# Two softmax attentions: value products with the values stationary, in pairs of heads, and one wait moved

## The chip, the cores and the metric

One core of one Trainium2 chip runs the whole program. The metric is the device time of one execution in microseconds (us); the runs of one kernel are given as a median with the lowest and highest. In this text PE is the matrix engine (PEld its weight loads), DVE the vector engine, ACT the scalar engine, POOL is GpSimd, and SP is the queue that issues the DMAs.

## The reference, cut to what matters

The program is a chain of two blocks of layers on 512 tokens of width 1024. Two of its parts are softmax attentions with 8 heads of 64 columns of values each, computed in tiles of 128 queries:

- the first (tag `dsa`, in the first layer) attends over 16 meta tokens and up to 512 tokens, with a mask of selected keys and a bias per head. It has five query tiles: tile 0 holds the 16 meta tokens, tile t the next 128 tokens, with 16 + 128 t keys. Its output is multiplied with `silu(gate)`;
- the second (tag `mla`, in the second block) is causal, with four query tiles of 128 t keys and no gate.

```python
logits = jnp.where(ok[:, None], q @ k * dh ** -0.5 + bias, NEG_INF)
p = jax.nn.softmax(logits, axis=-1)
out = p @ v                       # per head, 64 columns of values
```

What follows each attention is a projection of the 512 concatenated columns, for which the kernel wants them transposed: value columns on partitions, tokens along the row, split into a high and a low part.

## The kernel before, in words

Every engine's program is written out by hand, in its own function, and the engines meet on semaphores. All dense layers take float32 weights as a high and a low fp32r part (`wh`, `wl`) and do three products per k-step (lines 487, 491 and 494). ACT makes the high part (L460), POOL the low part (L467), SP loads the raw weights two blocks ahead.

**The attentions** are written once, as `soft_pe`, `soft_dve` and `soft_act`, and called with a `Soft` object for each. A step i is one head of one query tile (8 steps to a tile). On PE, step i is:

1. `turn(i)`: transposes of the exponentials of step i into PSUM, one matmul instruction for each 128 keys (L790), and in the first attention one for the 16 meta keys into a bank of its own (L787). It waits for exp(i), and from the second step on for `meta_out(i-1)`, the copy out of that one bank.
2. `scores(i+2)`: the score products of two heads ahead (L775); in the first attention 64 rows of the array are used. Ahead of them stand, in some steps, six matmuls whose result nobody reads (L2427).
3. `values(i-1)`: for each 128 keys one product with the transposed weights stationary (128 x 128) and 64 columns of values moving (L805); the output has the queries on partitions. A float32 product of this kind is two matmul instructions.
4. at the second step of a tile, `mixed`: four transposes (L819) of the previous tile's 512 output columns into bank 7.
5. `fill(i)`: k-steps of a dense projection, six matmuls each in the first attention. There the first eight steps have 8, 8, 4, 4, 4, 4, 2 and 2 k-steps, the next 24 steps one each, and in the widest tile every second step has one. The second attention has one k-step of three matmuls in each of its first 16 steps, and none after.

On DVE, step i is: an eviction of a finished unit of the projection, if there is one (`between`); in the second and third step of a tile's successor the product with the gate and the low part; `spread(i)`, that is the copy of the transposed meta weights from PSUM to `pt` (L871) and the reciprocal of one sum per query (L873); then `logits(i+2)`: scale, bias and maximum in two operations in the first attention (L860, L862), in one in the second (L853); then `out(i-1)`: the 64 output columns times the reciprocal (L882). On ACT it is exp(i) with the sum, and the copy of the transposed weights of step i-1 to `pt` (L930). POOL adds mask and bias for a step of the first attention once logits(i-2) are out.

An attention ends with the last head's output, `mixed`, the product with the gate (L720, or a copy, L718), the high part on ACT and the low part on DVE; the next projection waits for that.

**The second layer's first blocks** (`cq`, block C0; `ck`; `cv` in two blocks; then `cg`) follow the first layer's output projection. SP issues the loads of two constant packs (`K[1]`, `K[3]`) once that projection's last unit is done, and PE waits for both (`side_in` at 64) ahead of block C0; on PE they are first read in `rotate_pe`, ahead of the second `cv` block. C0 also waits, k-step by k-step, for the low part of the normalised input (L561, on DVE) and for its low weights; after its first unit come the sums of squares over columns (L585, L587).

## Time and profile before

| | us |
|---|---|
| median of three runs (lowest to highest) | 2676.27 (2669.82 to 2676.31) |
| the profiled execution | 2674.49 |
| its span, first to last instruction | 2672.7 |
| first attention, from its first scores on PE to its last low part on DVE | 283.7 to 432.4 |
| second attention, likewise | 1299.8 to 1363.9 |

The span is what the trace shows; the execution's own time is 1.8 us longer. PE's rows give the time from the start of a group's first matmul to the modelled end of its last one; matmuls overlap, so the pace of a group is read from the starts of two groups that follow each other. In such a row `128*64 128x256` is the stationary operand's rows and columns, then the moving operand's partitions and elements. A bracket behind a row is idle time of the engine ahead of it, with what ended it.

### The profile page before, as it was taken

How to read it: one execution, taken by the hardware profiler on the slowest of the kernel's cores; microseconds unless marked ns; L12 is line 12 of the kernel's file. 1: busy time of each engine (PE TensorE's matmuls, PEld its weight loads, DVE VectorE, ACT ScalarE, POOL GpSimd, SP SyncE). 2: the span in 40 equal slices, each digit the busy share in tenths (PEclk: the TensorE clock that was granted, in tenths of full speed). 3: DMA queues.
4: the chain of work that ended last, by engine and by line, in shares of the span. 5: the costliest groups of instructions: out<-in, count | busy, mean ns of one | idle time of the engine just before them, and what ended most of it. 6: DMA issues, size and time to landing. Idle time of an engine off the chain costs nothing.

```text
span 2672.7 us, 31906 instructions
## 1 busy us (share of the span) xinstructions
PE 2578.0 (96%) x13187; PEld 2119.2 (79%) x13187; DVE 1031.0 (39%) x1743; ACT 883.4 (33%) x1289; POOL 1075.9 (40%) x830
## 2 busy tenths in 40 slices
PE   7999998998999999999899999999999999999999
PEld 6888887886667888878778888878888788888887
DVE  3655456224455222255563121342222444431222
ACT  4433334226663222243542222332222322322221
POOL 3233143331134444443224444444444454454443
PEclk9999998999999999999999999999999999999999
DMA  4121102220022323221122323233322222323232
GB/s 129 55 73 47 66 25 72 67 77 32 24 71 92 108 91 99 87 81 58 56 64 82 106 94 97 79 105 100 95 95 91 99 95 95 95 95 95 95 95 79
DMA packets 215851, 217.78 MB, mean 81 GB/s; under 512 B 10599, under 2 KB 213090, under 8 KB 215706
## 3 DMA queue, kind: packets, MB, share of 16 engines
q1 hardware_dynamic: 215504, 215.68, 25.4%
q8 instruction: 105, 1.72, 0.3%
q14 instruction: 40, 0.33, 0.0%
q10 hardware_dynamic: 202, 0.06, 0.0%
HBM read 213.60 MB, written 2.12 MB: 81 GB/s over the span
## 4 chain that ended last, share of the span: by engine, by line
PE 88%; DVE 5%; ACT 3%; POOL 1%; issue 1%; DMA 1%; ACTq 0%; DVEq 0%; SPq 0%
PE ps L491 67%; PE ps L487 8%; PE ps L494 3%; PE ps L805 2%; PE ps L775 2%; POOL wl L467 1%; ACT wh L460 1%; PE ps L790 1%; PE ps L2427 1%; PE ps L2036 1%; PE ps L2000 1%; DVE score L1585 1%; DVE top L1584 1%; PE ps L1481 0%; PE ps L1980 0%
## 5 line engine op out<-in xcount | busy, mean ns | idle before, releaser
L467 POOL TENSOR_TENSOR wl<-raw,wh 128x512 fp32r<-128x512 f32 x794 | 1046.9, 1349 | 1521.8 <-ACT wh L460 1521.8
L491 PE MATMUL ps<-NH,wh 128*128 128x512 f32 (+1 forms) x1824 | 722.0, 396 | 21.7 <-POOL wl L467 11.3
L491 PE MATMUL ps<-NL,wh 128*128 128x512 f32 (+1 forms) x1824 | 716.8, 393 | 0.0
L491 PE MATMUL ps<-NH,wl 128*128 128x512 f32 (+1 forms) x1824 | 715.8, 392 | 0.0
L460 ACT ACTIVATE wh<-raw 128x2048 fp32r<-128x2048 f32 (+4 forms) x219 | 380.6, 1738 | 490.1 <-PE ps L491 431.5
L491 PEld LDWEIGHTS ps<-NH,wh 128*128 128x128 f32 (+1 forms) x1824 | 345.7, 190 | 104.2 <-POOL wl L467 14.4
L491 PEld LDWEIGHTS ps<-NL,wh 128*128 128x128 f32 (+1 forms) x1824 | 345.3, 189 | 74.8 <-issue 1.7
L491 PEld LDWEIGHTS ps<-NH,wl 128*128 128x128 f32 (+1 forms) x1824 | 345.4, 189 | 73.9
L491 PE MATMUL ps<-GH,wl 128*128 128x512 f32 x832 | 332.9, 400 | 0.0
L491 PE MATMUL ps<-GH,wh 128*128 128x512 f32 x832 | 329.7, 396 | 2.3 <-DVE GL L729 2.3
L491 PE MATMUL ps<-GL,wh 128*128 128x512 f32 x832 | 329.4, 396 | 0.0
L997 DVE SCALAR_TENSOR_TENSOR H<-ps,H 128x512 f32<-128x512 f32 x96 | 66.3, 691 | 341.9 <-PE ps L491 341.9
L491 PEld LDWEIGHTS ps<-GL,wh 128*128 128x128 f32 x832 | 157.1, 189 | 39.8
L491 PEld LDWEIGHTS ps<-GH,wh 128*128 128x128 f32 x832 | 157.3, 189 | 39.1 <-issue 2.6
L491 PEld LDWEIGHTS ps<-GH,wl 128*128 128x128 f32 x832 | 157.0, 189 | 36.5
L964 ACT ACTIVATE GH<-tmp 128x512 fp32r<-128x512 f32 x88 | 55.7, 633 | 374.8 <-DVE tmp L990 374.8
L960 ACT ACTIVATE sg<-sg 128x512 f32<-128x512 f32 x88 | 55.7, 633 | 316.9 <-DVE sg L981 316.9
L981 DVE TENSOR_TENSOR sg<-ps,rstd 128x512 f32<-128x512 f32 x66 | 45.6, 691 | 236.8 <-PE ps L491 236.7
L987 DVE TENSOR_TENSOR tmp<-ps,rstd 128x512 f32<-128x512 f32 x66 | 45.6, 691 | 211.9 <-PE ps L491 211.9
L487 PE MATMUL ps<-NH,wh 128*128 128x264 f32 (+1 forms) x448 | 97.0, 298 | 7.1 <-ACT aqT L1605 4.0
L992 DVE TENSOR_TENSOR GL<-tmp,GH 128x512 fp32r<-128x512 f32 x88 | 73.3, 833 | 61.5 <-ACT GH L964 61.5
L494 PE MATMUL ps<-wh,NH 128*128 128x256 f32 (+1 forms) x320 | 91.6, 286 | 2.1 <-ACT bv L1614 2.1
(391 smaller groups left out, 3014.1 us busy)
## 6 DMA issues: line engine op xcount, KB each, us to landing
raw<-in_ffn_w_gate SPq DMA_DIRECT2D x44, 1024.0 KB, 5.4
raw<-in_ffn_w_up SPq DMA_DIRECT2D x44, 1024.0 KB, 5.3
raw<-in_ffn_w_down SPq DMA_DIRECT2D x32, 1024.0 KB, 5.0
raw<-in_w_in_ab SPq DMA_DIRECT2D x16, 1024.0 KB, 5.5
raw<-in_w_in_cd SPq DMA_DIRECT2D x14, 1024.0 KB, 5.0
raw<-in_ffn_w_down SPq DMA_DIRECT2D x16, 768.0 KB, 4.3
raw<-in_c_w_in SPq DMA_DIRECT2D x12, 1024.0 KB, 5.1
raw<-in_w_out_ab SPq DMA_DIRECT2D x8, 512.0 KB, 3.5
```

Source lines behind the costliest of these rows:

```text
L460: nc.scalar.activation(wh[:, b % 2, 0:k, 0:w], raw[:, b % 2, 0:k, 0:w], ACT.Copy).then_inc(S("weights_high"), 1)
L467: ins = nc.gpsimd.tensor_tensor(wl[:, b % 2, ks, 0:w], raw[:, b % 2, ks, 0:w], wh[:, b % 2, ks, 0:w].bitcast(F32), ALU.subtract)
L487: last = nc.tensor.matmul(ps[0:m1 - m0, bank + h, 0:T // 2], w[:, s, k, m0:m1], x(k)[:, h * (T // 2):(h + 1) * (T // 2)], start=start, sto ...
L491: last = nc.tensor.matmul(ps[0:m1 - m0, bank, 0:SEQ], w[:, s, k, m0:m1], x(k), start=start, stop=stop)
L494: last = nc.tensor.matmul(ps[0:n_tok, bank, 0:total], x(k)[:, c0:c0 + n_tok], w[:, s, k, 0:total], start=start, stop=stop)
L775: last = nc.tensor.matmul(ps[0:n, A.score_at[i % len(A.score_at)] + x, 0:w], A.q(h, c0, n), A.k(h, x * w, w), start=True, stop=True)
L805: last = nc.tensor.matmul(ps[0:n, A.value_at[i % len(A.value_at)], 256:256 + HD], A.pt[:, i % 2, a0:a0 + n], A.v(kt, h), start=(x == 0), s ...
L960: nc.scalar.activation(sg[:, i, :], sg[:, i, :], ACT.Silu).then_inc(S("gate_silu"), 1)
L964: nc.scalar.activation(GH[:, 2 * p_ + i, :], tmp[:, i, 0:SEQ], ACT.Copy).then_inc(S("hidden_high"), 1)
L981: nc.vector.tensor_tensor(sg[:, i, :], ps[:, bank_of(u + i), :], r, ALU.mult).then_inc(S("evac_dve"), 1)
L992: nc.vector.tensor_tensor(GL[:, 2 * p_ + i, :], tmp[:, i, 0:SEQ], GH[:, 2 * p_ + i, :].bitcast(F32), ALU.subtract).then_inc(S("hidden_low" ...
L997: nc.vector.scalar_tensor_tensor(out=H[:, m, META:T], in0=ps[:, bank_of(u), :], scalar=0.5, in1=H[:, m, META:T], op0=ALU.mult, op1=ALU.add ...
```

## The change

In both attentions the value products are turned round. For a pair of heads and each 128 keys there are now two products that stand next to each other: 64 columns of values stationary, 128 columns of transposed weights moving, the first head's output on partitions 0 to 63 and the second's on 64 to 127. They run at every second step, for the two heads before. The output is then already transposed, in one of two banks a tile, and `mixed` is gone.

The division by the sums, which was per query on partitions, moves with it. `invert` takes the reciprocals of a tile's eight sums, each repeated 64 times, as one operation with 512 elements a partition; `spread` on PE, at the second step of the next tile, multiplies them with the identity (a plain float32 product, two matmul instructions each, where `mixed` had transposes of one) to have them transposed, in a bank that the attention uses otherwise too: the meta bank in the first, the first bank of `turn` in the second. `weigh` multiplies that with the gate (or copies it), and `gated` multiplies the value products with it. `turn` at a tile's third step waits for `weigh`.

On DVE the order within a step becomes: `invert` (first step of a tile), `between`, `logits(i+2)`, then `meta_out(i)`; the per-head `out` and the per-head reciprocals are gone. The transposed weights have four buffers in place of two (`pt`, `mpt`), the first tile of the first attention keeps its own (`pt_first`); the new `pt` is cleared at step 7, between other work. PE's wait for the constants moves from ahead of C0 to ahead of `rotate_pe`.

The core of the diff (unchanged waits and the constructor's renamed fields left out):

```diff
+            self.spread_at = self.meta_at if meta else self.turn_at[0]
+
+        def probs(self, i):
+            return pt_first[:, i % 2, :] if i < self.skip else self.pt[:, i % 4, :]
+
+        def probs_free(self, i):
+            return i - 1 if i < self.skip else i - 3
...
+            if i % HEADS == 2 and i > HEADS:
+                pe.wait_ge(S(tg + "_weighed"), i // HEADS)
...
         def values(i):
+
             t, h = A.steps[i]
             c0, n = token_tile(t)
-            if i >= A.skip:
-                pe.wait_ge(S(tg + "_turned_out"), i + 1 - A.skip)
+            ti, p_ = i // HEADS, h // 2
+            if i + 1 >= A.skip:
+                pe.wait_ge(S(tg + "_turned_out"), i + 2 - A.skip)
             if A.meta:
-                pe.wait_ge(S(tg + "_meta_out"), i + 1)
-            if i >= len(A.value_at):
-                pe.wait_ge(S(tg + "_values_out"), i + 1 - len(A.value_at))
+                pe.wait_ge(S(tg + "_meta_out"), i + 2)
+            if h == 0 and ti >= 2:
+                pe.wait_ge(S(tg + "_gated"), ti - 1)
             kts = ([0] if A.meta else []) + list(range(1, t + 1))
             for x, kt in enumerate(kts):
                 a0 = 4 * P if kt == 0 else (kt - 1) * P
-                last = nc.tensor.matmul(ps[0:n, A.value_at[i % len(A.value_at)], 256:256 + HD], A.pt[:, i % 2, a0:a0 + n], A.v(kt, h),
-                                        start=(x == 0), stop=(x == len(kts) - 1))
-            last.then_inc(S(tg + "_values"), 1)
-
-        def mixed(ti):
-            t = A.tiles[ti]
-            c0, n = token_tile(t)
-            i = HEADS * ti + HEADS - 1
-            pe.wait_ge(S(tg + "_values_out"), i + 1)
-            if A.mix_at in A.score_at:
-                pe.wait_ge(S(tg + "_logits"), min(i + 2, N))
-            if A.own_mix and ti:
-                pe.wait_ge(S(tg + "_gated"), ti)
-            for q in range(4):
-                last = nc.tensor.transpose(ps[:, A.mix_at, q * P:q * P + n], A.rows_of(ti)[0:n, q * P:(q + 1) * P], ident[0:n, 0:n])
-            last.then_inc(S(tg + "_turned"), 1)
-        for i in range(A.ahead):
-            scores(i)
+                for y in range(2):
+                    last = nc.tensor.matmul(ps[y * HD:(y + 1) * HD, A.out_at[ti % 2], p_ * P:p_ * P + n], A.v(kt, h + y), A.probs(i + y)[:, a0:a0 + n],
+                                            start=(x == 0), stop=(x == len(kts) - 1))
+                    if x == len(kts) - 1:
+                        last.then_inc(S(tg + "_values"), 1)
+
+        def spread(ti):
+
+            c0, n = A.tail_slots(ti)
+            last_step = min(HEADS * ti + 9, N - 1)
+            pe.wait_ge(S(tg + "_recip"), ti + 1)
+            if A.meta:
+                pe.wait_ge(S(tg + "_meta_out"), last_step + 1)
+            else:
+                pe.wait_ge(S(tg + "_turned_out"), N if ti == len(A.tiles) - 1 else last_step)
+            for p_ in range(4):
+                last = nc.tensor.matmul(ps[:, A.spread_at, p_ * P:p_ * P + n], A.factors[0:n, p_ * P:(p_ + 1) * P], ident[0:n, 0:n], start=True, stop=True)
+            last.then_inc(S(tg + "_spread"), 1)
+        scores(0)
+        scores(1)
         for i in range(N):
-            if A.ahead == 1 and i + 1 < N:
-                scores(i + 1)
             turn(i)
-            if A.ahead == 2 and i + 2 < N:
+            if i + 2 < N:
                 scores(i + 2)
-            if i >= 1:
-                values(i - 1)
-                if i % HEADS == (1 if A.own_mix else 0) and i > 1:
-                    mixed(i // HEADS - 1)
+            if i % 2 == 0 and i:
+                values(i - 2)
+            if i % HEADS == 1 and i > HEADS:
+                spread(i // HEADS - 1)
             if A.fill:
                 A.fill(i)
-        values(N - 1)
-        mixed(len(A.tiles) - 1)
+        spread(len(A.tiles) - 1)
+        values(N - 2)
 
...
-        def spread(i):
+        def meta_out(i):
             t, h = A.steps[i]
             c0, n = token_tile(t)
-            if A.meta:
-                dve.wait_ge(S(tg + "_probs_turned"), i + 1)
-                if i >= 2:
-                    dve.wait_ge(S(tg + "_values"), i - 1)
-                nc.vector.tensor_copy(A.pt[0:META, i % 2, 4 * P:4 * P + n], ps[0:META, A.meta_at, 0:n]).then_inc(S(tg + "_meta_out"), 1)
-            dve.wait_ge(S(tg + "_exp"), i + 1)
-            step(dve, nc.vector.reciprocal(A.mx[0:n, 2 + i % 4, :], A.mx[0:n, 2 + i % 4, :]))
-
-        def out(i):
-            t, h = A.steps[i]
-            c0, n = token_tile(t)
-            ti = i // HEADS
-            dve.wait_ge(S(tg + "_values"), i + 1)
-            if ti >= 2 and h == 0:
-                dve.wait_ge(S(tg + "_turned"), ti - 1)
-            nc.vector.tensor_scalar(A.rows_of(ti)[0:n, h * HD:(h + 1) * HD], ps[0:n, A.value_at[i % len(A.value_at)], 256:256 + HD],
-                                    A.mx[0:n, 2 + i % 4, :], None, ALU.mult).then_inc(S(tg + "_values_out"), 1)
-        for i in range(A.ahead):
-            logits(i)
+            dve.wait_ge(S(tg + "_probs_turned"), i + 1)
+            if A.probs_free(i) > 0:
+                dve.wait_ge(S(tg + "_values"), A.probs_free(i))
+            nc.vector.tensor_copy(A.probs(i)[0:META, 4 * P:4 * P + n], ps[0:META, A.meta_at, 0:n]).then_inc(S(tg + "_meta_out"), 1)
+
+        def invert(ti):
+            c0, n = A.tail_slots(ti)
+            dve.wait_ge(S(tg + "_exp"), HEADS * ti + HEADS)
+            r = A.mx[0:n, A.sums(ti):A.sums(ti) + HEADS, :].broadcast_to([n, HEADS, HD])
+            nc.vector.reciprocal(A.factors[0:n, :].rearrange("p (h e) -> p h e", h=HEADS), r).then_inc(S(tg + "_recip"), 1)
+
+        def weigh(ti):
+
+            c0, n = A.tail_slots(ti)
+            dve.wait_ge(S(tg + "_spread"), ti + 1)
+            w4 = A.weighed[:, 0:4 * n].rearrange("p (q c) -> p q c", q=4)
+            s4 = ps[:, A.spread_at, :].rearrange("p (q c) -> p q c", q=4)[:, :, 0:n]
+            if A.gate is None:
+                ins = nc.vector.tensor_copy(w4, s4)
+            else:
+                A.gate_ready(dve)
+                ins = nc.vector.tensor_tensor(w4, s4, A.gate[:, :, c0:c0 + n], ALU.mult)
+            ins.then_inc(S(tg + "_weighed"), 1)
+
+        def gated(ti):
+            c0, n = A.tail_slots(ti)
+            dve.wait_ge(S(tg + "_weighed"), ti + 1)
+            dve.wait_ge(S(tg + "_values"), HEADS * ti + HEADS)
+            if ti >= 2:
+                dve.wait_ge(S(tg + "_mix_low"), ti - 1)
+            w4 = A.weighed[:, 0:4 * n].rearrange("p (q c) -> p q c", q=4)
+            s4 = ps[:, A.out_at[ti % 2], :].rearrange("p (q c) -> p q c", q=4)[:, :, 0:n]
+            t4 = tmp[:, ti % 2, 0:4 * n].rearrange("p (q c) -> p q c", q=4)
+            nc.vector.tensor_tensor(t4, s4, w4, ALU.mult).then_inc(S(tg + "_gated"), 1)
+        logits(0)
+        logits(1)
         for i in range(N):
-            if A.ahead == 1 and i + 1 < N:
-                logits(i + 1)
+            ti = i // HEADS - 1
+            if ti >= 0 and i % HEADS == 0:
+                invert(ti)
             if A.between:
                 A.between(dve, i)
-            ti = i // HEADS - 1
-            if A.own_mix and ti >= 0 and i % HEADS == 2:
-                if A.gate_ready:
-                    A.gate_ready(dve)
-                gate_mul(dve, tg, ti, ps[:, A.mix_at, :], A.gate, A.tiles[ti], A.off)
-            if A.own_mix and ti >= 0 and i % HEADS == 3:
+            if i + 2 < N:
+                logits(i + 2)
+            if A.meta:
+                meta_out(i)
+            if ti >= 0 and i % HEADS == 1:
+                weigh(ti)
+                gated(ti)
+            if ti >= 0 and i % HEADS == 3:
                 gate_low(dve, tg, ti, A.tile0, A.tiles[ti], A.off)
-            spread(i)
-            if A.ahead == 2 and i + 2 < N:
-                logits(i + 2)
-            if i >= 1:
-                out(i - 1)
-                if not A.own_mix and i % HEADS == 0:
-                    gate_dve(dve, tg, ti, ps[:, A.mix_at, :], A.gate, A.tile0, A.tiles[ti], A.off)
-        out(N - 1)
         ti = len(A.tiles) - 1
-        gate_dve(dve, tg, ti, ps[:, A.mix_at, :], A.gate, A.tile0, A.tiles[ti], A.off)
+        invert(ti)
+        weigh(ti)
+        gated(ti)
+        gate_low(dve, tg, ti, A.tile0, A.tiles[ti], A.off)
 
...
-            if i >= 4:
-                act.wait_ge(S(tg + "_values_out"), i - 3)
+            if ti >= 2 and h == 0:
+                act.wait_ge(S(tg + "_recip"), ti - 1)
             w = A.width(t)
+            x = A.sums(ti) + h
             nc.scalar.activation(A.lg[0:n, i % 2, 0:w], A.lg[0:n, i % 2, 0:w], ACT.Exp, bias=A.mx[0:n, i % 2, :], scale=-1.0 if A.negated else 1.0,
-                                 accum_out=A.mx[0:n, 2 + i % 4, :]).then_inc(S(tg + "_exp"), 1)
+                                 accum_out=A.mx[0:n, x, :]).then_inc(S(tg + "_exp"), 1)
 
         def turned(i):
...
+        if eng is dve_e[0] and i == 7:
+            eng.wait_ge(S("unit_done"), BLOCKS[ag[-1][0]].unit0 + ag[-1][1] + 1)
+            step(eng, nc.vector.memset(pt[:, :, 4 * P:5 * P], 0.0))
...
-        pe.wait_ge(S("side_in"), 64)
         n1, l1 = (lambda m: NH1[:, m, :]), (lambda m: NL1[:, m, :])
         nx, lx = (lambda m: NH1[:, m, META:T]), (lambda m: NL1[:, m, META:T])
         for b in range(C0, FIRST["dq0"]):
             if b == FIRST["cv"] + 1:
+                pe.wait_ge(S("side_in"), 64)
                 rotate_pe(pe)
```

## Rows read from the trace of the kernel before

**Rows 1.** Page: busy us (share of span) and instructions, each engine.

```profile
PE 2578.0 (96%) x13187; PEld 2119.2 (79%) x13187; DVE 1031.0 (39%) x1743; ACT 883.4 (33%) x1289; POOL 1075.9 (40%) x830
```

**Rows 2.** Timeline, PE, 357-358.7: start us, us, engine, line, operation [idle before].

```profile
357.05 0.88 PE L805 MATMUL ps<-av,pt 128*128 128x64 f32 x6
358.55 0.27 PE L787 MATMUL ps<-K,lg 128*16 128x128 f32 x1
```

**Rows 3.** Timeline, DVE, the same stretch, same columns.

```profile
357.21 0.50 DVE L860 SCALAR_TENSOR_TENSOR lg<-ps,rq,bm_first 128x272 f32<-128x272 f32 x1 [1.10 <-issue]
357.75 0.44 DVE L862 TENSOR_REDUCE mx<-lg 128x1 f32<-128x272 f32 x1
```

**Rows 4.** DVE groups by form, 283-431 us: count | busy us, mean ns.

```profile
L871 DVE COPY pt<-ps 16x128 f32<-16x128 f32 x32 | 8.8, 276 | 10.6 <-PE ps L790 10.5
L860 DVE SCALAR_TENSOR_TENSOR lg<-ps,rq,bm 128x528 f32<-128x528 f32 x8 | 6.1, 767 | 9.0 <-issue 6.0 <-DVE mx L873 3.0
L862 DVE TENSOR_REDUCE mx<-lg 128x1 f32<-128x528 f32 x8 | 5.6, 703 | 0.3
```

**Rows 5.** Timeline, PE, 411.4 to 415.4: two heads of the widest tile.

```profile
411.57 0.27 PE L787 MATMUL ps<-K,lg 128*16 128x128 f32 x1
414.01 1.33 PE L805 MATMUL ps<-av,pt 128*128 128x64 f32 x10
415.18 0.27 PE L787 MATMUL ps<-K,lg 128*16 128x128 f32 x1
```

**Rows 6.** Instructions of line 618: min/median/max ns, first and last start.

```profile
L618 DVE RECIPROCAL rstd<-rstd x8: 3352/3352/3410, 51.4 to 2307.2; 128x512 f32<-128x512 f32 x6, 128x528 f32<-128x528 f32 x2
```

**Rows 7.** Timeline, ends of both attentions: PE, then DVE.

```profile
425.22 0.27 PE L787 MATMUL ps<-K,lg 128*16 128x128 f32 x1
...
430.37 0.69 DVE L720 TENSOR_TENSOR tmp<-ps,agT 128x512 f32<-128x512 f32 x1 [1.21 <-PE ps L819]
...
1356.98 0.61 PE L790 MATMUL ps<-K,mlg 128*128 128x128 f32 x4
...
1361.83 0.69 DVE L718 COPY tmp<-ps 128x512 f32<-128x512 f32 x1 [1.12 <-PE ps L819]
```

**Rows 8.** Timeline, PE, 348 to 352: a tile's first step.

```profile
348.47 0.27 PE L787 MATMUL ps<-K,lg 128*16 128x128 f32 x1
351.55 0.27 PE L787 MATMUL ps<-K,lg 128*16 128x128 f32 x1
```

**Rows 9.** Timeline, PE, 774 to 778: the stick-breaking layer's value products.

```profile
774.21 3.38 PE L2036 MATMUL ps<-weight,dv 16*64 16x512 f32 x20
777.51 0.50 PE L491 MATMUL ps<-MHs,wh 128*128 128x512 f32 x1
```

**Rows 10.** Timeline, PE, 1341.4 to 1347: the second attention, a tile's first steps.

```profile
1341.52 0.78 PE L805 MATMUL ps<-kvtok,mpt 128*128 128x64 f32 x6
1344.50 1.02 PE L775 MATMUL ps<-ktT,qtT 96*128 96x512 f32 x2
1345.36 1.00 PE L805 MATMUL ps<-kvtok,mpt 128*128 128x64 f32 x8
1346.64 0.60 PE L790 MATMUL ps<-K,mlg 128*128 128x128 f32 x4
```

**Rows 11.** DVE groups by form, 1299 to 1364 us: the widest logits.

```profile
L853 DVE CUSTOM_DVE_ANT_0 mlg<-ps,K,qroot 128x512 f32<-128x512 f32 x8 | 6.0, 751 | 6.9 <-PE ps L775 4.8 <-DVE mmx L873 2.1
```

**Rows 12.** Timeline, around the first block of the second layer: PE, DVE, POOL.

```profile
463.80 0.80 PE L491 MATMUL ps<-NH,wh 128*128 128x512 f32 x1 [6.14 <-DMA K<-in_const]
472.38 1.19 PE L585 MATMUL ps<-K,rstd 128*16 128x1 f32 x10
...
462.06 1.76 DVE L561 SCALAR_TENSOR_TENSOR NL<-H,gain,NH 128x528 fp32r<-128x528 f32 x1
...
453.90 5.97 POOL L467 TENSOR_TENSOR wl<-raw,wh 128x512 fp32r<-128x512 f32 x4 [3.64 <-ACT wh L460]
```

**Rows 13.** Windows: PE, PEld, DVE, ACT, POOL busy (x), clock, DMA share, GB/s.

```profile
463.80:470.00 6.20, 6.20 (x15) 4.85 (x16) 1.72 (x2) 0.00 (x0) 2.86 (x2) 0.50 0.56 184
```

More of the change, by code:

```diff
@@ L739, in program, with __init__, sums, tail_slots @@
     class Soft:
-        def __init__(self, tag, tiles, q, k, v, width, scale, bias, off, lg, pt, oa, mx, gate, tile0, meta, banks, fill=None, between=None,
-                     oa_first=None, gate_ready=None, spare=None, one_bank=False, ahead=1, negated=False):
+        def __init__(self, tag, tiles, q, k, v, width, scale, bias, off, lg, pt, weighed, factors, mx, gate, tile0, meta, banks, fill=None, between=None,
+                     gate_ready=None, spare=None, one_bank=False, negated=False):
             self.tag, self.tiles, self.q, self.k, self.v = tag, tiles, q, k, v
             self.width, self.scale, self.bias, self.off, self.lg, self.pt = width, scale, bias, off, lg, pt
-            self.oa, self.mx, self.gate, self.tile0, self.meta = oa, mx, gate, tile0, meta
-            self.score_at, self.turn_at, self.meta_at, self.value_at, self.mix_at = banks
-            self.fill, self.between = fill, between
-            self.oa_first, self.gate_ready, self.spare, self.one_bank = oa_first, gate_ready, spare, one_bank
-            self.ahead, self.negated = ahead, negated
-            self.own_mix = self.mix_at not in self.score_at and self.mix_at != self.meta_at
+            self.weighed, self.factors, self.mx, self.gate, self.tile0, self.meta = weighed, factors, mx, gate, tile0, meta
+            self.score_at, self.turn_at, self.meta_at, self.out_at = banks
+            self.fill, self.between, self.gate_ready, self.spare = fill, between, gate_ready, spare
+            self.one_bank, self.negated = one_bank, negated
             self.skip = HEADS * meta
             self.steps = [(t, h) for t in tiles for h in range(HEADS)]
-        def rows_of(self, ti):
-            return self.oa_first if ti == 0 and self.oa_first is not None else self.oa[:, ti % 2, :]
+            self.spread_at = self.meta_at if meta else self.turn_at[0]
[3 more added lines that the diff above has]
+            return i - 1 if i < self.skip else i - 3
+        def sums(self, ti):
+            return 2 + HEADS * (ti % 2)
+        def tail_slots(self, ti):
+            c0, n = token_tile(self.tiles[ti])
+            return c0 - self.off, n
     def soft_pe(pe, A, ready):
@@ L769, in scores @@
                 pe.wait_ge(S(tg + "_logits"), i + 1 - len(A.score_at))
-            if i % HEADS == 2 and i > HEADS and A.mix_at in A.score_at:
-                pe.wait_ge(S(tg + "_gated"), i // HEADS)
             if A.spare:
@@ L855, in logits @@
                 return
-            if A.one_bank:
-                o, z = A.lg[0:n, i % 2, 0:w], ps[0:n, s0, 0:w]
-            else:
-                o, z, b = halves(A.lg[0:n, i % 2, 0:w], w), ps[0:n, s0:s0 + 2, 0:w // 2], halves(b, w)
+            o, z, b = halves(A.lg[0:n, i % 2, 0:w], w), ps[0:n, s0:s0 + 2, 0:w // 2], halves(b, w)
             nc.vector.scalar_tensor_tensor(out=o, in0=z, scalar=A.scale(t, n, h), in1=b, op0=ALU.mult, op1=ALU.add).then_inc(S(tg + "_logits"), 1)
@@ L936, in soft_act @@
                 A.between(act, i)
-            if i % HEADS == (2 if A.own_mix else 0) and i > 2:
+            if i % HEADS == 2 and i > 2:
                 gate_act(act, tg, i // HEADS - 1, A.tile0, A.tiles[i // HEADS - 1], A.off)
@@ L1038, in program @@
                lambda kt, h: kvtok[:, kt - 1, h * P + HD:(h + 1) * P], lambda t: P * t, lambda t, n, h: qroot[0:n, t - 1, h:h + 1],
[L1039 to L1040 removed]
+               lambda dve, i, t, h, n, w: const("causal", SEQ - P * t, w), META, mlg, mpt, mweighed, mfactors, mmx, None, 4, False, ((0, 1), (4, 6), None, (5, 7)),
+               None, mla_between, one_bank=True, negated=True)
     def second_sp(sp):
@@ L1440, in program @@
                lambda kt, h: av[:, kt, h * HD:(h + 1) * HD],
-               lambda t: META + P * t, lambda t, n, h: rq[0:n, t:t + 1], None, 0, lg, pt, oa, mx, agT, 0, True, ((0,), (2,), 3, (4,), 7),
-               None, dsa_between, oa_meta, lambda e: e.wait_ge(S("gate_silu"), 8), ahead=2)
+               lambda t: META + P * t, lambda t, n, h: rq[0:n, t:t + 1], None, 0, lg, pt, weighed, factors, mx, agT, 0, True, ((0,), (2,), 3, (4, 7)),
+               None, dsa_between, lambda e: e.wait_ge(S("gate_silu"), 8))
     def units_of(name):
@@ L2333, in _ @@
             pass
-        step(dve, nc.vector.memset(pt[:, :, 4 * P:5 * P], 0.0))
+        step(dve, nc.vector.memset(pt_first[:, :, 4 * P:5 * P], 0.0))
         soft_dve(dve, dsa, lambda e: e.wait_ge(S("strip_out"), HEADS))
```

25 lines of the change are left out of this document (13 added, 12 removed).

## The prediction

> **What bounds the kernel now.** I read the page's first part, then the timeline of one plain step of the first attention on PE and on DVE, then the places where the change adds something. The page says that PE is busy 96% of the span and no other engine over 40% besides its own weight loads [rows 1]. That is a mean over stages, so it says little of what happens when an attention step loses PE work; the timeline does. The profiled execution took 2674.49 us (span 2672.7 and 1.8 around it), 1.8 under the median of the runs shown (2676.27); the sum is made against 2674.5. A measurement of this kernel tells some 0.3%, 8.0 us, from no change.
>
> A plain step of tile 2 (width 272): from the start of the value products to the next head's transposes are 1.50 us, with no idle bracket [rows 2]. Six value matmuls take about 0.69 of it (0.107 to 0.115 each), the filler of the output projection 0.81. Beside it DVE starts the logits of two heads ahead 0.16 after the value products start, because the scores end there: 0.50, then 0.44 for the maximum, with 0.04 between [rows 3]. The small copy of the meta transposes (0.28) [rows 4] stands ahead of the logits in DVE's order now, so PE never waits for logits before it may transpose the next head. In the widest tile logits and maximum take 0.77 and 0.70 [rows 4], and every second step has no filler: value products to next transposes 1.17 [rows 5].
>
> **The change, part by part.** *Meta copy behind the logits (first attention).* soft_dve now issues logits(i+2), then meta_out(i). turn(i+1) needs meta_out(i), the bank being single. So after the scores end, the next transposes wait 0.16 + 0.50 + 0.04 + 0.44 + 0.04 + 0.28, and some 0.05 for the semaphore: 1.51 at tile 2; 0.77 and 0.70 in place of 0.50 and 0.44 give 2.04 at tile 4, and 128 columns are worth 0.27. The cover is what PE does meanwhile. On odd steps that is now only the filler, 0.81, as values moved to even steps: at tile 2 1.51 against 1.50 before, nothing won; tiles 1 and 3 come out alike (1.25 against about 1.28, 1.78 against 1.73). The last two steps of tiles 1 to 3 wait for the next, wider tile: 6 x 0.25 = +1.5. In tile 4 the odd step had 1.17: 2 x 0.87 = +1.7. On even steps PE sets the pace: value pair and filler, priced below, 0.64 + 0.2 + 0.81 = 1.65, +0.15 on nine steps, +1.4. Together +4.6 (2 to 8, by the semaphore and the switch).
>
> *The reciprocals.* Removed are one-element reciprocals, hidden; added is one of 512 elements per tile. The rows have that form elsewhere: 3.35 us, not the 0.69 of other 128x512 operations [rows 6, 7]. It stands first in DVE's step 8(t+1), ahead of an eviction of the filler, the logits and the meta copy. The first step of tile 2 took 3.08 [rows 8]. After: reciprocal to 3.34, eviction 0.69 and 0.04 to 4.07, logits, maximum, copy and semaphore (0.04 + 0.98 + 0.04 + 0.28 + 0.05) to 5.46: +2.4. Four tiles: +9.6 (7 if the start is earlier by half a step's slack, 12 if GpSimd slows DVE).
>
> *Spread and weigh.* Four transposes of one matmul instruction become four fp32 products of two: 8 x 0.107 = 0.86 for 0.43. spread(t) also waits for the meta copy, so wait and spread no longer overlap: tile 2's second step had 0.69 + 0.43 + 0.81 = 1.93 behind the scores, and gets 1.51 + 0.05 + 0.86 + 0.81 = 3.23, +1.3; three such +3.9. The next turn waits for weigh (0.69 and two semaphores, 0.8), which the filler covers. In tile 4 that step has no filler: 2.04 + 0.05 + 0.86 + 0.8 = 3.75 against 1.17 + 0.43: +2.2. Together +6.1 (5 to 7).
>
> *Value pairs.* Products with 64 columns stationary in two halves of the array stand in the stick-breaking layer: 20 instructions, ten pairs, 2 x (512 + 512 + 384 + 256 + 128) = 3584 columns a half, in 3.30 us [rows 9]. One score matmul of 512 columns takes 0.43 [rows 10], so 3584 columns take 3.01: the halves run side by side, and 0.29 is left for entering and leaving. A pair pass of 128 columns is 0.107 against two of today's at 0.107 (eight value matmuls and four transposes in 1.28 us [rows 10]): half of the value time goes. Entering and leaving costs 0.2 of extra per pair (between 0 and the 0.29; the first attention changes row form today already). The Trainium skill, TensorEngine Tiling (Array Packing), Key Properties, says that a change of tiling mode drains TensorE; the 0.29 agrees. Were the switch free, nine even steps and nine pairs below would be 0.2 shorter each and the sum 3.6 lower, 2692.
>
> *Second attention.* It has no meta copy. Off the tile starts it is PE-bound, and pairs win 2 x 0.107 x tile less 0.2: about 0, 0.1, 0.4, 0.6, three pairs each: -3 (-4 to -2). At a tile's start: from scores of the step before (1341.52) to the third step's transposes (1346.64) were 5.12 [rows 10]. After, DVE runs logits 0.1 + 0.75 + 0.12 [rows 11], reciprocal 3.39, two more logits 2 x 0.87, weigh 0.73: 6.85, and turn waits for weigh: +1.8; the other two starts have narrower logits and an eviction more: three +5.7 (4 to 7).
>
> *Ends.* In the first attention the last head's transposes to the gate product took 430.37 - 425.22 = 5.15 [rows 7]. After: eviction and meta copy to 1.2, reciprocal to 4.6, spread 0.86, value pair 1.07 + 0.2, 6.75: +1.6, or +3.5 if PE, idle 4 us, comes back at half clock; I take +2.7. In the second, 1361.83 - 1356.98 = 4.85 [rows 7] becomes 3.4 + 0.86 + 1.06 = 5.4, +0.5 (full clock) to +2.3; I take +1.5.
>
> *At nothing.* The head outputs and small reciprocals that DVE loses were behind nothing that PE waits for. The first tile's steps have two to eight filler k-steps of 0.81 each, more than its 1.25; they also cover the moved memset of pt at step 7 (without that cover some 0.7, as other operations of that size). exp's new wait, for the reciprocal two tiles back, is long met. Behind weigh in DVE's queue stand gated and the next logits, whose scores end only after the turn that waits for weigh and the keep-busy matmuls, 2.44 us from turn to scores in the step of [rows 5]; gated's 0.69 fits.
>
> *The constant's wait.* PE sat idle 6.14 us before the second layer's first block, until a constant landed that PE first reads ahead of the layer's fourth block; the block's sums came at 472.38 [rows 12]. Without that wait the block starts when its low weights are ready, 453.90 + 5.97 = 459.87; its last k-step needs the low part of DVE at 462.06 + 1.76 = 463.82 [rows 12]. It ran its first fifteen matmuls in 6.20 us at the 1.2 GHz level [rows 13], 0.41 each, so 24 take 5.2 at 2.4 GHz: sums at 465.6 (the DVE sum of squares follows the low part by 1.78), a gain of 6.8; at 1.2 GHz 470, a gain of 2.2. The idle stretch shrinks from 6.1 to 2.2, so I take 6. Late next: nothing; the constants landed by 463.8, and DVE, which waits for them too, does so after the sums.
>
> **Sum.** +4.6 + 9.6 + 6.1 + 2.7 (first attention) - 3 + 5.7 + 1.5 (second) - 6 = +21.2: 2674.5 + 21.2 = 2696.
>
> **Rivals.** *PE alone paces the attentions* (the other side). Pairs save 0.23, 0.44, 0.66, 0.87 four times in the first attention (8.8) and 4.4 in the second, spreads give back 3.4, the wait 6: -15.8, 2659. For it: PE at 96%. Against: it decides by whether the meta copy is ready within the 0.81 of filler after the scores; the rows say 1.51. Chance 0.07.
> *A broadcast reciprocal is cheap*, 0.7 like other 128x512 operations: first steps +0.8 for +9.6, ends 0 for 4.2, second attention's starts 3 for 5.7: 2680. Against it [rows 6]. Chance 0.06.
> *The copy waits only in tile 4, or starts run ahead more than I think*: half of the losses, 2668 to 2682. Chance 0.07.
> *The clock falls in the stalls.* After 6.14 us of idle PE the granted clock was 0.50 and fifteen matmuls took 6.20 us [rows 13], 3.1 lost. Tile starts now leave PE idle some 2.4 of 5.5 us; four of them would add 12, seven 20: 2705 to 2716. The Trainium skill, TensorE: Matmul & The Clock Gate, What's actually happening, says that an idle TensorE is put back to half rate; the row agrees. Chance 0.18.
> *Forecast*: the terms' bounds added give 2684 to 2710, chance 0.62.
>
> **Numbers.** Predicted 2696. The range takes the forecast's own bounds down to its edge with the milder case and up into the clock case: 2682 to 2712. Faster (under 2668.2): PE alone and a sliver of the milder case, 0.08. Same: cheap reciprocal and part of the milder case, 0.08. Slower 0.84.
>
> **What would show it.** In the profile after: line 2036-like value pairs starting a few ns apart, half of today's value time; five and four 128x512 reciprocals of about 3.35 us in the attentions; PE's transposes (turn) released by DVE's copy to pt, 1.5 to 2 us after the scores; tile starts of some 5.5 us; PE idle about 4 us at the first attention's end; no wait for a constant at the second layer's first block, and its sums about 8 us after the block before ends in place of 15. The prediction is wrong if turn is released by exp as today, if the reciprocals are under 1 us, or if the clock stays at 1.2 GHz through much of the attentions.

## The result, and the profile after

The changed kernel takes 2705.41 us (median of 5 runs, 2701.62 to 2706.38) against 2675.91 for the kernel before (5 runs, 2669.82 to 2676.31): a ratio of 1.0113, 95% interval 1.0099 to 1.0127. Predicted were 2696 and a range of 2682 to 2712. Its profiled execution has a span of 2704.6, that is 31.9 more than before; the stages below are told from these two executions.

The page's first part, busy us of each engine, says as little after as before [rows 1]:

```profile
PE 2580.3 (95%) x13223; PEld 2110.4 (78%) x13223; DVE 1041.5 (39%) x1618; ACT 884.9 (33%) x1289; POOL 1075.6 (40%) x830
```

**Where the 31.9 lie.** The first attention, from its first scores to the low part of its last gate, went from 148.78 to 177.84: +29.1. The second went from 64.13 to 70.26: +6.1. Between them the constant's wait gave 5.1 back. The index stage ahead of the first attention, which the change does not touch, came out 3.8 longer at a lower clock; the rest adds to -2.0. The first attention's parts, each step taken from its first transpose to the next step's (us, summed):

| steps | before | after |
|---|---|---|
| 0 to 7, filler-bound | 39.41 | 38.76 |
| four first steps of a tile (8, 16, 24, 32) | 12.11 | 19.61 |
| four second steps (9, 17, 25, 33) | 14.68 | 23.18 |
| plain steps of tiles 1 to 3, even | 27.81 | 29.27 |
| plain steps of tiles 1 to 3, odd | 28.54 | 28.49 |
| plain steps of tile 4 (34 to 38) | 17.34 | 25.79 |
| last step to the end | 7.22 | 11.03 |

**A plain odd step.** Timeline of PE and then of DVE in the changed kernel, a step of tile 2 (start us, us, engine, line, operation, idle before and its releaser); it answers to [rows 2, 3]:

```profile
369.38 0.73 PE L784 MATMUL ps<-akT,aqT 64*128 64x136 f32 x4
370.04 0.51 PE L489 MATMUL ps<-MH,wh 128*128 128x264 f32 x2
...
371.45 0.27 PE L798 MATMUL ps<-K,lg 128*16 128x128 f32 x1 [0.42 <-DVE pt L880]
```

```profile
370.15 0.50 DVE L870 SCALAR_TENSOR_TENSOR lg<-ps,rq,bm_first 128x272 f32<-128x272 f32 x1 [2.29 <-PE ps L784]
370.68 0.43 DVE L872 TENSOR_REDUCE mx<-lg 128x1 f32<-128x272 f32 x1
371.04 0.27 DVE L880 COPY pt<-ps 16x128 f32<-16x128 f32 x1
```

The value products are gone from this step, and yet it is hardly shorter (3.21 for 3.31): logits, maximum and meta copy run one behind the other on DVE, and PE, done with the filler, waits 0.42 for the copy. From the end of the scores (370.11) to the next transposes are 1.34.

**A tile's first and second steps.** PE and DVE around the first step of tile 2, and PE in the second [rows 8]:

```profile
356.39 0.66 PE L819 MATMUL ps<-pt,av 128*64 128x128 f32 x8
358.40 0.48 PE L489 MATMUL ps<-MH,wh 128*128 128x264 f32 x2 [1.36 <-DVE H L1445]
...
359.46 0.27 PE L798 MATMUL ps<-K,lg 128*16 128x128 f32 x1
...
362.68 1.13 PE L834 MATMUL ps<-K,factors 128*128 128x128 f32 x8 [1.34 <-DVE pt L880]
...
364.79 0.27 PE L798 MATMUL ps<-K,lg 128*16 128x128 f32 x1 [0.26 <-DVE weighed L898]
```

```profile
354.36 3.33 DVE L886 RECIPROCAL factors<-mx 128x512 f32<-128x512 f32 x1
357.62 0.63 DVE L1445 TENSOR_TENSOR H<-ps,H 128x528 f32<-128x528 f32 x1
```

The reciprocal holds DVE for 3.33. What PE waits for first is not the copy but the filler's bank, which DVE has not yet evicted (1.36 idle). In the second step the products that spread the factors wait 1.34 for the copy, and behind the filler the third step's transposes wait 0.26 for `weigh`.

**A value pair.** PE, an even step of tile 2; the pairs answer to [rows 9]:

```profile
366.59 0.88 PE L819 MATMUL ps<-pt,av 128*64 128x128 f32 x12
367.40 0.51 PE L489 MATMUL ps<-MH,wh 128*128 128x264 f32 x2
```

Twelve instructions in six pairs, the two of a pair starting 7 ns apart, in 0.81 to the filler; one head's six of 64 columns took 0.69.

**The reciprocals** are where they were expected, answering to [rows 6] (min/median/max ns):

```profile
L886 DVE RECIPROCAL factors<-mx x5: 3329/3330/3330, 327.3 to 455.3; 128x512 f32<-128x512 f32 x4, 16x512 f32<-16x512 f32 x1
L886 DVE RECIPROCAL mfactors<-mmx x4: 3348/3348/3353, 1339.5 to 1386.5; 128x512 f32<-128x512 f32 x4
```

**The widest tile's clock.** Windows from step 32's first transpose into step 36 (busy us of PE, PEld, DVE, ACT, POOL; granted clock; DMA share; GB/s):

```profile
416.06:426.00 9.94, 6.42 (x47) 4.86 (x48) 6.90 (x8) 2.56 (x6) 2.72 (x3) 1.00 0.01 2
426.00:436.20 10.20, 9.22 (x47) 7.33 (x48) 3.04 (x5) 2.66 (x6) 1.50 (x2) 0.52 0.00 0
436.20:439.70 3.50, 2.37 (x13) 1.75 (x11) 1.06 (x2) 0.60 (x1) 0.24 (x1) 0.94 0.00 0
439.70:446.50 6.80, 6.05 (x31) 4.53 (x32) 3.27 (x6) 2.25 (x5) 1.06 (x1) 0.52 0.01 2
```

PE was busy 6.42 of 9.94 us; then the clock stood at 0.52, its 1.2 GHz level (half clock below), for 10.2 us, and again for 6.8. Steps 34 and 36, at that level, took 7.03 and 6.75 for 3.68 and 3.67 before.

**The end of the first attention** (PE, DVE), answering to [rows 7]:

```profile
458.70 2.08 PE L834 MATMUL ps<-K,factors 128*128 128x128 f32 x8 [3.70 <-DVE factors L886]
460.70 1.55 PE L819 MATMUL ps<-pt,av 128*64 128x128 f32 x12
```

```profile
455.31 3.33 DVE L886 RECIPROCAL factors<-mx 128x512 f32<-128x512 f32 x1
460.81 0.69 DVE L898 TENSOR_TENSOR weighed<-ps,agT 128x512 f32<-128x512 f32 x1 [2.17 <-PE ps L834]
```

PE idles 3.70 for the reciprocal and comes back at half clock: 2.08 for the eight products that took 1.13 above.

**A start in the second attention** (DVE, PE), answering to [rows 10]:

```profile
1371.70 3.35 DVE L886 RECIPROCAL mfactors<-mmx 128x512 f32<-128x512 f32 x1
...
1375.11 1.16 PE L834 MATMUL ps<-K,mfactors 128*128 128x128 f32 x8 [0.56 <-DVE mfactors L886]
```

That step went from 2.59 to 4.11. The last step and the end of that attention (from 1386.57) went from 6.93 to 9.58, in part at half clock (window):

```profile
1386.00:1399.00 13.00, 7.68 (x42) 6.03 (x38) 5.43 (x4) 2.22 (x5) 0.00 (x0) 0.61 0.00 0
```

**The block behind the constant** (PE; DVE; windows), answering to [rows 12, 13]:

```profile
493.69 0.50 PE L493 MATMUL ps<-NH,wh 128*128 128x512 f32 x1 [2.27 <-POOL wl L469]
...
501.04 1.19 PE L587 MATMUL ps<-K,rstd 128*16 128x1 f32 x10
...
495.83 1.77 DVE L563 SCALAR_TENSOR_TENSOR NL<-H,gain,NH 128x528 fp32r<-128x528 f32 x1
...
494.30:497.70 3.40, 3.40 (x10) 2.67 (x9) 3.40 (x3) 1.58 (x2) 3.40 (x3) 0.55 1.04 375
```

The idle stretch is 2.27 in place of 6.14 and ends on the low weights; the sums come 9.6 after the block before ends (491.43), for 14.7. Between the two PE rows no idle time stands: the sums wait for PE's own 24 matmuls, and seven of these ran at half clock, 0.43 from start to start in place of 0.235, some 1.5 us in all with the two at its edges.

### The profile page after: what moved, and what is told of

Read it like the earlier page. It is cut to its first block, busy times and chain, and to the rows that moved or that the text cites. A ratio compares the mean times of both kernels' runs of the same rounds, so it can differ in the third digit from the quotient of the medians.

```text
span 2704.6 us, 31713 instructions
## 1 busy us (share of the span) xinstructions
PE 2580.3 (95%) x13223; PEld 2110.4 (78%) x13223; DVE 1041.5 (39%) x1618; ACT 884.9 (33%) x1289; POOL 1075.6 (40%) x830
## 4 chain that ended last, share of the span: by engine, by line
PE 75%; DVE 4%; ACT 2%; POOL 2%; issue 1%; DVEq 0%; ACTq 0%
PE ps L493 65%; PE ps L496 2%; PE ps L489 2%; POOL wl L469 2%; ACT wh L462 1%; PE ps L784 1%; PE ps L819 1%; PE ps L2066 1%; PE ps L2030 1%; PE ps L2010 1%; PE ps L801 0%; DVE rstd L570 0%; DVE both L569 0%; DVE NL L563 0%; DVE rstd L620 0%
## 5 line engine op out<-in xcount | busy, mean ns | idle before, releaser
L489 PE MATMUL ps<-NL,wh 128*128 128x264 f32 (+1 forms) x448 | 93.7, 292 | 0.0
```

The lines of the kernel that those rows point to most:

```text
L489: last = nc.tensor.matmul(ps[0:m1 - m0, bank + h, 0:T // 2], w[:, s, k, m0:m1], x(k)[:, h * (T // 2):(h + 1) * (T // 2)], start=start, sto ...
```

## The experiments

Ratios stand against the kernel before, timed beside each kernel on the same chip.

| kernel | median us | before | ratio (95% interval) |
|---|---|---|---|
| after | 2705.41 | 2675.91 | 1.0113 (1.0099 to 1.0127) |
| 1 after, copy first | 2677.2 | 2670.33 | 1.0033 (1.0014 to 1.0052) |
| 2 after, short reciprocal | 2682.79 | 2670.33 | 1.0052 (1.0040 to 1.0064) |
| 3 after, both | 2662.61 | 2670.33 | 0.9976 (0.9965 to 0.9987) |
| 4 before, wait moved | 2668.72 | 2670.33 | 0.9996 (0.9987 to 1.0005) |
| 5 after, keep-busy | 2691.42 | 2674.63 | 1.0075 (1.0061 to 1.0090) |
| 6 before, copy behind | 2675.01 | 2674.63 | 1.0009 (1.0000 to 1.0019) |
| 7 both, wait back | 2668.61 | 2674.63 | 0.9981 (0.9972 to 0.9990) |
| 8 both, values first | 2661.1 | 2674.63 | 0.9958 (0.9944 to 0.9972) |

The parts of the first attention in the profiled executions, in us as in the first table:

| steps | before | after | 1 | 2 | 3 | 5 | 6 | 8 |
|---|---|---|---|---|---|---|---|---|
| first | 12.11 | 19.61 | 20.56 | 12.76 | 12.53 | 19.58 | 12.75 | 12.55 |
| second | 14.68 | 23.18 | 20.43 | 23.12 | 15.99 | 22.61 | 15.01 | 15.94 |
| even | 27.81 | 29.27 | 31.76 | 30.38 | 29.08 | 31.23 | 28.35 | 29.05 |
| odd | 28.54 | 28.49 | 22.51 | 28.52 | 22.48 | 29.62 | 29.07 | 22.50 |
| tile 4 | 17.34 | 25.79 | 19.02 | 23.39 | 15.85 | 19.10 | 18.55 | 15.84 |
| end | 7.22 | 11.03 | 10.45 | 8.59 | 8.83 | 9.01 | 6.77 | 6.76 |

Some of these sums hold steps at half clock that ran at full clock in other columns: steps 24 to 26 and tile 4 in 1, step 10 and tile 4 in 2, steps 10 and 11 in 5, step 25 in after, 2 and 5, and the end in before, after, 1, 2 and 3.

**1. The copy ahead of the logits.**

```diff
+            if A.meta:
+                meta_out(i)
             if i + 2 < N:
                 logits(i + 2)
-            if A.meta:
-                meta_out(i)
```

> After's kernel with one edit: in the first attention DVE issues the meta copy of step i ahead of the logits of step i+2, as the kernel before does. Theory (the queue order on DVE sets the pace of the plain and the second steps): plain odd steps lose their wait for the copy and fall to what PE has to do, 3.21 to about 2.6 us in tile 2 and 3.08 to about 2.2 in tile 3; second steps lose 1.0 to 1.5 us each; first steps and the second attention stay as they are; with tile 4's stalls the half clock of that tile goes too. Together 17 to 25 us less than after, 2680 to 2688. Rival (PE's own work, the switches of form and the doubled spread, is what got longer): within 3 us of after's 2705.

Some 21 us less than after (0.0080 of 2675). The odd step that answers to the one above, PE's rows:

```profile
372.30 0.51 PE L489 MATMUL ps<-MH,wh 128*128 128x264 f32 x2
...
373.14 0.27 PE L798 MATMUL ps<-K,lg 128*16 128x128 f32 x1
```

The transposes follow the filler with no idle bracket: 2.64 (from 370.50) in place of 3.21. The nine odd plain steps of tiles 1 to 3 lost 6.0 us, and tile 4 lost 6.8. First steps stay long, as expected. The expectation that tile 4's half clock goes too did not hold in this execution: steps 24 to 26 ran partly at half clock, and so did steps 33 and 34, with 7.21 and 6.97 (4.92 and 3.80 in kernel 3). So the second steps lost 2.7, where 4 to 6 were expected. Windows:

```profile
378.00:396.00 18.00, 15.79 (x83) 13.07 (x83) 10.14 (x15) 4.64 (x12) 4.12 (x4) 0.62 0.00 1
416.00:440.00 24.00, 22.80 (x134) 17.71 (x134) 11.00 (x19) 7.18 (x16) 5.00 (x4) 0.72 0.00 1
```

Both stretches begin at or just behind a wait for the eviction that the reciprocal delays: PE idles 2.21 before 382.68 and 1.93 before 415.01.

Its twelve runs spread from 2670.1 to 2701.3, and the mean granted clock of each goes with it: 0.989 gave 2670.1, 0.986 gave 2676.6, 0.975 gave 2701.3. The stalls that the reciprocals leave are the likely reason that the clock falls further in some executions; kernel 3, which has neither the late copy nor the long reciprocal, spread from 2658.3 to 2668.1 over seven runs.

**2. The reciprocal of eight sums.**

```diff
-            r = A.mx[...].broadcast_to([n, HEADS, HD])
-            nc.vector.reciprocal(A.factors[...], r)
+            r = A.mx[...]
+            step(dve, nc.vector.reciprocal(r, r))
+            nc.vector.tensor_copy(A.factors[...], r.broadcast_to([n, HEADS, HD]))
```

> After's kernel with one edit in both attentions: the reciprocal is taken of the 8 sums of a row (in place), and a copy then spreads the 8 results over 512 columns. Theory (the 3.35 us of the 512-element reciprocal are what the tile starts and ends wait for): first steps fall by 1.1 to 1.8 us each (5.9 in all), the end of each attention by 2.6, the starts of the second attention by some 3.5 in all: 14 us less than after, 2686 to 2695. The plain steps stay as in after. Rival (behind the reciprocal the eviction, the logits and the meta copy would hold PE as long): under 5 us, 2700 or more.

Some 16 us less than after (0.0061). Groups of the two new lines (min/median/max ns):

```profile
L886 DVE RECIPROCAL mx<-mx x5: 180/181/183, 322.2 to 442.5; 128x8 f32<-128x8 f32 x4, 16x8 f32<-16x8 f32 x1
```

```profile
L887 DVE COPY factors<-mx x5: 415/459/1367, 322.5 to 442.7; 128x512 f32<-128x512 f32 x4, 16x512 f32<-16x512 f32 x1
```

0.18 and 0.46 in place of 3.33. First steps fell by 6.9, the end by 2.4, the second attention from 70.26 to 62.48, where 3.3 of the 7.8 was half clock in after's execution (kernel 5, with the same long reciprocals there and at full clock, took 66.97). Odd and second steps stayed long, as they do where the copy stands behind the logits.

**3. Both.** The diffs of 1 and 2 together.

> After's kernel with the edits of both other runs: meta copy ahead of the logits, and the reciprocal of 8 sums with a copy. Theory (two separate causes, so that their gains add, and nothing else lost time): 2660 to 2668, faster than the kernel before, near the 2659 that the prediction gave for PE alone setting the pace. Rival (switching forms of the array and the products that spread the factors cost more than the pairs save): 2676 or more, with PE busy and not waiting in the attentions.

The gains add: 21 + 16, and 37 measured (0.0137). The kernel is now faster than before, by 0.24%, so the change of form and the doubled spread cost less than the pairs save. The step table says what is left of them: second steps +1.3 and even steps +1.3 against before, first steps +0.4, all plain steps together -6.3, and the end +1.6, in part at half clock.

**4. The constant's wait alone.**

```diff
-        pe.wait_ge(S("side_in"), 64)
...
             if b == FIRST["cv"] + 1:
+                pe.wait_ge(S("side_in"), 64)
                 rotate_pe(pe)
```

> The kernel before with one edit: PE's wait for the constant stands ahead of the layer's fourth block and not at its first. Theory: the sums of the first block come 5 to 6 us sooner and nothing behind them takes it back: 2670 (2668 to 2672). Rival (the time is lost again at a later wait or by a clock that stays lower): within 1.5 us of before's 2676.

The profiled execution shows the gain where it was expected, PE's rows:

```profile
459.90 0.79 PE L491 MATMUL ps<-NH,wh 128*128 128x512 f32 x1 [2.26 <-POOL wl L467]
...
467.19 1.19 PE L585 MATMUL ps<-K,rstd 128*16 128x1 f32 x10
```

467.19 against 472.38 [rows 12], with the stages ahead ending within 0.1 of each other. The medians do not: 1 us faster, between 3.5 faster and 1.3 slower. The expectation failed; run 7 bears on the reason.

**5. Extra matmuls in tile 4's waits of the changed kernel.**

```diff
+        def keep_busy(i, count):
+            if count:
+                pe.wait_ge(S("dsa_gated"), 3 if i == 33 else 4)
+            for x in range(count):
+                nc.tensor.matmul(ps[:, 4 if i == 33 else 7, 0:T // 2],
+                                 MH[:, 4 + x % 4, 0:P], MH[:, 5, 0:T // 2], start=True, stop=True)
...
+            if A.meta:
+                keep_busy(i, {33: 6, 35: 12, 37: 12, 39: 24}.get(i, 0))
```

(and 12 ahead of step 33's spread)

> After's kernel with extra matmuls whose results nobody reads, in a bank that is free, in the waits of the first attention's widest tile: 12 ahead of the factors' products of step 33, 6 behind them, 12 in steps 35 and 37, 24 ahead of the end's products (some 0.12 us each, inside waits of 2 us). Theory (some 8 of the 13.4 us that this tile lost come from the half clock, which follows the idle PE): the tile falls from 38.2 us to about 30 with its clock at 1.0, the time to 2694 to 2699. Rival (the clock falls for something else, or the extra matmuls stand in the way of the transposes): 2704 or more.

Some 10 us less than after (0.0038), with more work, and no other change than the waits for the free bank. Windows of the same tile:

```profile
410.00:420.00 10.00, 7.41 (x56) 5.70 (x55) 7.03 (x8) 2.85 (x8) 2.60 (x2) 1.00 0.01 2
420.00:430.00 10.00, 9.51 (x76) 7.82 (x75) 4.70 (x8) 3.16 (x7) 2.63 (x2) 1.00 0.00 0
430.00:440.00 10.00, 9.80 (x74) 7.83 (x72) 4.33 (x7) 3.45 (x7) 1.31 (x1) 1.00 0.01 2
```

Clock 1.00 throughout; steps 34 and 36 took 3.80 each, the tile 31.0 for 38.2, and the end 9.0 for 11.0. The granted clock of the five runs is 0.983 to 0.988, of after's five 0.979 to 0.981. The clock rival's mechanism is shown: idle PE in the waits, then 1.2 GHz. By the Trainium skill, TensorE: Matmul & The Clock Gate, What's actually happening, it is activity that TensorE's rate follows; the run agrees. The second attention, which the edit leaves alone, ran at full clock in this execution.

**6. The kernel before with after's order on DVE.**

```diff
-            spread(i)
             if A.ahead == 2 and i + 2 < N:
                 logits(i + 2)
+            spread(i)
```

> The kernel before with one edit: DVE issues the meta copy (and the small reciprocal behind it) after the logits of two heads ahead, in after's order, while the value products stay one head at a time. Theory (the wait for the copy is as long as in after, but the value products of every step, 0.69 us in tile 2, cover what the filler does not): plain steps of tiles 1 to 3 within 0.1 us of before; the widest tile's steps without filler lose 0.87 each; 0 to 4 us slower than before. Rival (the order alone costs what putting it back gave, 22 us): 15 us slower or more.

2.4 us slower (0 to 5). Steps 18 to 21, in tile 2, are still 3.31 to a hundredth; in tile 4 the plain steps without filler lose 0.8. PE's rows there:

```profile
414.96 1.33 PE L805 MATMUL ps<-av,pt 128*128 128x64 f32 x10
416.91 0.27 PE L787 MATMUL ps<-K,lg 128*16 128x128 f32 x1 [0.61 <-DVE pt L871]
```

So the order alone costs next to nothing: what made it dear in the plain steps is that the pairs took the value products, its cover, out of every second step. In the second steps it is the new products that wait for the copy; from kernel 2 to kernel 3 these four steps fell by 7.1, of which a part is half clock in kernel 2's step 25.

**7. Both repairs, the wait put back.** The diff of 4 in reverse, on kernel 3.

> The kernel with both repairs (meta copy first, reciprocal of 8 sums), and PE's wait for the constant put back to the first block of the second layer. Theory (the wait costs what the traces with and without it showed, sums 5 us later): 4 to 6 us more than the kernel with both repairs beside it. Rival (half clock in that block was bad luck of the profiled run, and most executions lose only the part at full clock, as the 1.6 us of the run that moved the wait alone suggest): 1 to 3 us more.

1.3 us more than kernel 3 by the ratios, each with an interval of some 3 us either way; the expectation was 4 to 6, its rival's 1 to 3. PE's rows:

```profile
462.83 0.79 PE L493 MATMUL ps<-NH,wh 128*128 128x512 f32 x1 [5.01 <-DMA K<-in_const]
470.70 1.19 PE L587 MATMUL ps<-K,rstd 128*16 128x1 f32 x10
```

From the end of the block before (457.83) the sums now start at 12.9; in kernel 3 (462.57 - 452.99) at 9.6, as in all seven executions profiled without the wait (9.55 to 9.62). That is 3.3, not 5. Kernel 6, whose wait is in place too, shows 13.0. Here the constant landed 1.1 earlier than in before's profiled execution and fewer matmuls ran at half clock, which is also there without the wait. So the 5 us belonged to one execution; 3.3 is what two others show, and the medians, 1.1 and 1.3, cannot tell 3.3 from nothing. Kernel 7 is still 0.19% faster than before, so the pairs with both repairs win without the moved wait.

**8. Both repairs, the last value pair first.**

```diff
-        spread(len(A.tiles) - 1)
         values(N - 2)
+        spread(len(A.tiles) - 1)
```

> The kernel with both repairs, and at the end of each attention the last value pair issued ahead of the products that spread the factors. Theory (PE waits there for the reciprocal and its copy, and the pair fits into that wait): the first attention's end 8.8 to about 6.8 us, the second's 5.8 to about 4.8; 2 to 3 us less than the kernel with both repairs. Rival (the products then start behind a pair that runs at half clock, and the weights come later): within 1 us.

The best version: 0.42% faster than before, 4.8 us under kernel 3 by the ratios (the intervals overlap), 2.9 by the spans, of which the two attentions show some 1.6. PE and DVE at the first attention's end:

```profile
420.15 1.31 PE L819 MATMUL ps<-pt,av 128*64 128x128 f32 x20 [0.81 <-ACT pt L958]
421.39 1.16 PE L834 MATMUL ps<-K,factors 128*128 128x128 f32 x8
```

```profile
419.80 1.44 DVE L887 COPY factors<-mx 128x512 f32<-128x512 f32 x1
422.58 0.69 DVE L899 TENSOR_TENSOR weighed<-ps,agT 128x512 f32<-128x512 f32 x1 [1.35 <-PE ps L834]
```

The products that spread the factors in kernel 3, at the end of the first attention and of the second:

```profile
421.54 2.08 PE L834 MATMUL ps<-K,factors 128*128 128x128 f32 x8 [1.95 <-DVE factors L887]
...
1346.94 1.13 PE L834 MATMUL ps<-K,mfactors 128*128 128x128 f32 x8 [0.78 <-ACT mpt L958]
```

The pair fits into the wait for the factors, and the end takes 6.76 for 8.83. PE also stays at full clock, where in kernel 3 products and pair ran at half clock (2.08 and 1.96), so a good part of the gain is the clock's. In the second attention the expectation failed: there the products waited for the last transposes' copy, not for the factors, and stand now behind the pair, which runs at full clock; that end took 6.37 for 5.80, and the attention 63.05 for 62.48.

## Why the prediction held, and where its sizes were off

It said 2696 with a likeliest course, and the runs show its parts: the meta copy behind the logits (run 1), the long reciprocal (run 2), and pairs and switches whose cost is small (run 3: even steps +1.3, where +1.4 was forecast). Against its own sum of +21.2 the spans differ by 31.9. Term by term:

- **Plain steps**, +4.6: +9.9, of which half clock 6.7. At full clock it is +3.2 (+1.41 in tiles 1 to 3, +1.76 in tile 4 in run 5; +1.7 was forecast there). Even steps gave +1.46, as forecast +1.4.
- **First steps**, +9.6: +7.5. The reciprocal was priced right, but what it delayed first was the eviction that frees the filler's bank; the copy ended together with the filler.
- **Second steps**, +6.1: +8.5. In tile 2 the next transposes were forecast 3.23 behind the scores and came 3.45 behind; 0.26 of that is the wait for `weigh`, which the forecast took as covered by the filler. Tile 3's step ran into half clock (granted 0.53 from 392.0 to 395.4), and tile 4's took 2.45 more than before even at full clock (run 5), where 2.2 was taken.
- **The first end**, +2.7: +3.8, above its bound of 3.5, PE coming back at half clock as the upper bound had it. At full clock (run 5) it is +1.8, where +1.6 was forecast for that case.
- **The second attention**, -3 + 5.7 + 1.5 = +4.2: +6.1. The three starts gave +4.4, the end +2.65 (1.8 of it half clock: run 5 has 7.78 for 9.58), half clock in its first two steps +1.2, and the rest -2.1. The -3 is not what its terms give: 2 x 0.107 x tile less 0.2 is 0, 0.2, 0.4 and 0.7, with three pairs each -4.
- **The pairs**: 0.81 for 12 instructions, six passes of 0.107 and 0.17 for entering and leaving, where 0.2 was taken.
- **The wait**, -6: -5.1 between the two profiled executions, 3.3 between later ones, and nothing that the medians can tell. The sums come 9.6 behind the block before, where 8 was forecast; half clock in the block makes up most of the difference. DVE's low part, whose last piece ends at 497.60, is not late: the matmul that needs it starts at 500.48.

With run 5's times where after ran at half clock, these terms add to some +18, 3 under the forecast; half clock added some 12.5. So the likeliest course set the sign and most of the size, and the rival of the clock, given 0.18, came on top of it instead of in its place, with about the 12 that it named as its lower size. (That rival's interval begins at 2705, though 2696 + 12 is 2708.) That 2705.41 lies within the forecast's own bounds as well, 2684 to 2710, is in part luck: their sum has half clock only at the two ends and in the constant's block. The step that mis-sized the sum is the treatment of forecast and clock as alternatives: tile 4's waits of up to 1.9 us were priced at full clock, and the same waits brought the clock down, 7.2 us in that tile (38.23 to 31.01 in run 5). Of the signs of being wrong that the prediction names, 1.2 GHz through much of the attentions came nearest: the granted clock over the two is 0.91 and 0.92, so about a sixth of the time.

The 3.8 of the untouched index stage are chance: in ten profiled executions with the same code there, the first attention began between 282.2 and 287.5. The rival that PE alone paces (15.8 us less than before) is not reached even with both repairs: kernel 3 has 0.24%, some 6 us, and kernel 8 has 0.42%, some 11.

## What to carry to other kernels

When work is taken off the bounding engine, look first at which waits that work covered: a fixed order on another engine that cost some 2 us (run 6) was worth 21 us in the changed kernel (run 1), where its cover was gone and new products waited for the same copy. Take a reciprocal before a broadcast, not behind it (0.18 and 0.46 us in place of 3.33), and send a small copy that frees a bank ahead of longer work in its queue. Price a stall on TensorE twice, once as time and once as what the clock may take afterwards; extra matmuls into a free bank show which of the two it was.

## What was not expected of the hardware

The copy that spreads the factors takes 0.43 us when GpSimd rests and took 1.43 at the first attention's end, where GpSimd was splitting weights. Timeline of kernel 3, POOL:

```profile
419.94 2.67 POOL L469 TENSOR_TENSOR wl<-raw,wh 128x512 fp32r<-128x512 f32 x2 [8.40 <-ACT wh L462]
```

and DVE:

```profile
420.06 1.43 DVE L887 COPY factors<-mx 128x512 f32<-128x512 f32 x1
```

The first of the two splits ended at 421.20, and the copy 0.29 later. The other three copies of that shape in kernel 3's first attention, which started while GpSimd added a mask (L2257), took 0.52, 0.65 and 0.79, and each ended 0.28 or 0.29 behind that operation; the four in the second attention, with GpSimd at rest, took 0.43. The Trainium skill, SBUF — State Buffer, Who interferes with whom, says that a DVE copy can take the port pair that it shares with GpSimd, and that the one that comes second blocks until the other is through. These rows agree. No run moved a GpSimd operation by itself, so that this is the port is a reading.

The half clock does not keep to one place: it shows in tile 4 of after, in steps 24 to 26 and in tile 4 of kernel 1, in steps 10 and 11 of kernel 5 (4.94 and 3.90 for the 3.05 and 2.77 of the same code in after), and in the first block of the second layer in every kernel profiled. The twelve runs of kernel 1 lie 31 us apart, and their granted clock goes with it.
